# Keys normed, turned and stored inside the first projection, tile by tile

**Profiler page.** How to read it: one execution, slowest core, us unless ns; L and a number is a source line. 1 busy time by engine, 2 the same in 40 slices (tenths; PEclk the granted TensorE clock), 3 DMA queues, 4 the chain that set the end, 5 groups by cost and what they waited for, 6 DMA issues and landing times. The chain is left out here.

```text
span 4475.0 us, 52247 instructions
## 1 busy us (share of the span) xinstructions
PE 3904.7 (87%) x19882; PEld 3180.7 (71%) x19882; DVE 2178.5 (49%) x4270; ACT 1550.5 (35%) x2446; POOL 655.0 (15%) x530
## 2 busy tenths in 40 slices
PE   7779887898859867788888888989999999979999
PEld 4445454455448555687877787889999999958787
DVE  5528988988953584333333334344444444420200
ACT  2115555665635333333333332132222222221211
POOL 0000000000000003222222220011111111124443
PEclk9889998999979678788998889999999999989999
DMA  2242221121142201110111104312121111154433
GB/s 92 73 113 70 55 62 48 54 61 38 48 151 80 59 9 43 45 36 27 37 31 33 27 31 145 109 40 57 38 57 38 54 40 47 38 180 149 127 119 107
DMA packets 286923, 298.53 MB, mean 67 GB/s; under 512 B 33679, under 2 KB 231183, under 8 KB 281706
## 3 DMA queue, kind: packets, MB, share of 16 engines
q1 hardware_dynamic: 271678, 258.37, 20.2%
q0 software_dynamic: 2112, 20.97, 1.2%
q10 hardware_dynamic: 12944, 16.67, 1.1%
HBM read 202.15 MB, written 94.10 MB: 66 GB/s over the span
## 5 line engine op out<-in xcount | busy, mean ns | idle before, releaser
L531 PE MATMUL chan_p_g<-ht,chan_w 128*128 128x412 f32 (+1 forms) x1760 | 676.5, 528 | 63.3 <-ACT chan_flat L579 34.1
L942 PE MATMUL up_p_g<-ht_high,up_wh 128*128 128x412 f32 (+1 forms) x1760 | 617.9, 351 | 0.0
L942 PE MATMUL up_p_g<-ht_high,up_wl 128*128 128x412 f32 (+1 forms) x1760 | 615.5, 350 | 0.0
L942 PE MATMUL up_p_g<-ht_low,up_wh 128*128 128x412 f32 (+1 forms) x1760 | 615.4, 350 | 0.0
L531 PEld LDWEIGHTS chan_p_g<-ht,chan_w 128*128 128x128 f32 x1760 | 341.9, 197 | 309.4 <-issue 229.2
L963 ACT ACTIVATE up_pre<-up_p_g 128x412 f32<-128x412 f32 (+1 forms) x220 | 113.5, 516 | 739.0 <-PE up_p_g L942 739.0
L1341 ACT ACTIVATE chan_signed<-chan_sc,chan_trial 128x512 bf16<-128x512 f32 (+6 forms) x224 | 304.9, 1361 | 148.5 <-DVE chan_trial L1396 127.7
L942 PEld LDWEIGHTS up_p_g<-ht_high,up_wh 128*128 128x128 f32 x1760 | 331.7, 188 | 1.7 <-POOL up_wl L999 0.4
L942 PEld LDWEIGHTS up_p_g<-ht_low,up_wh 128*128 128x128 f32 x1760 | 331.5, 188 | 1.3
L942 PEld LDWEIGHTS up_p_g<-ht_high,up_wl 128*128 128x128 f32 x1760 | 331.4, 188 | 0.6
L1031 DVE TENSOR_SCALAR up_acc<-up_pre,up_taps 128x2048 f32<-128x2048 f32 x44 | 59.3, 1347 | 558.7 <-ACT up_pre L963 558.7
(11 more groups left out here) (561 smaller groups left out, 7104.0 us busy)
## 6 DMA issues: line engine op xcount, KB each, us to landing
down_a<-scratch_act SPq DMA_DIRECT2D x88, 512.0 KB, 3.7
scratch_act<-up_acc SPq DMA_DIRECT2D x22, 1028.0 KB, 5.2
up_w<-in_w_up SPq DMA_DIRECT2D x44, 512.0 KB, 6.4
chan_iq<-scratch_iq SPq DMA_DIRECT2D x28, 512.0 KB, 7.3
scratch_qkv<-chan_acc SPq DMA_DIRECT2D x12, 1028.0 KB, 4.6
mid_raw<-scratch_qkv SPq DMA_DIRECT2D x16, 768.0 KB, 5.4
chan_w<-in_w_in SPq DMA_DIRECT2D x22, 512.0 KB, 4.6
proj_x<-in_x_prompt SPq DMA_DIRECT2D x16, 512.0 KB, 3.7
```

Source lines behind the costliest of these rows:

```text
L531: last = pe.matmul(p_g[u % BANKS][:, 0:cols.stop - cols.start], weights[:, k, :], K.ht[:, k, cols], start=(k == 0), stop=(k == KD - 1))
L942: last = pe.matmul(p_g[u][:, 0:cols.stop - cols.start], wp[s][:, k, :], hp[:, k, cols], start=(k == 0 and m == 0), stop=(k == KD - 1 and m ...
```

**Timings so far.**

| | before |
|---|---|
| median of 3 runs | 4459.24 us (4457.6 to 4464.49) |
| profiled execution, time | 4476.26 us |
| profiled execution, span | 4475.0 us |
| PE busy | 3904.7 us (87%) |
| DVE busy | 2178.5 us (49%) |
| ACT busy | 1550.5 us (35%) |
| POOL busy | 655.0 us (15%) |
| mean granted TensorE clock | 0.917 |

**Task.**

```python
def rms_norm(x, gain):
    xf = x.astype(jnp.float32)
    y = xf * lax.rsqrt(jnp.mean(xf * xf, axis=-1, keepdims=True) + EPS)
    return (y * gain.astype(jnp.float32)).astype(x.dtype)

h = rms_norm(x, norm_mix[l])
proj = jnp.einsum('btd,de->bte', h, w_in[l])
qkv, z, a, b, dq, dk, dv, iq, ik, iw = jnp.split(proj, SPLIT_POINTS, axis=-1)
...
k = rms_norm(dk.reshape(bsz, t, DSA_KV_HEADS, HEAD_DIM), k_norm[l])
v = dv.reshape(bsz, t, DSA_KV_HEADS, HEAD_DIM)
```

**Patch.** The work of `keys` is put into the loop of `project`, one tile at a time, with stages that lag behind the projection: VectorE norms the keys of tile i-4 in its turn i and copies the transposed keys of tile i-6; GpSimd stages a normed tile; TensorE transposes tile i-5 after its matmuls of turn i. The stores to DRAM are issued from ScalarE's queue in quarters of four tiles, the three small ones of the samples from SyncE. The two PSUM buffers of the small columns become one, so that one bank is left for the transposed keys. The block `keys` is dropped, and the wait for all stores stands at the end of `project`.

```diff
--- before.py
+++ after.py
@@ -212,7 +212,7 @@
         yield 1.0
 
 
-def project(nc, K, x_prompt, x_sample, norm_mix, w_in):
+def project(nc, K, x_prompt, x_sample, norm_mix, w_in, k_norm, outs):
 
 
     RING = 4
@@ -224,11 +224,17 @@
         w_kv = c.sb("w_kv", [P, KD, 2 * KVH * HD])
         w_small = c.sb("w_small", [P, KD, SMALL])
         span, ge, diff = c.sb("span", [P, 256]), c.sb("ge", [P, 256]), c.sb("diff", [P, BUCKETS, QH])
+        sq = c.sb("sq", [P, KVH, HD])
+        k_stat = c.sb("k_stat", [P, 4, TILES, KVH])
+        k_gain = c.sb("k_gain", [P, HD])
+        st = [c.sb(f"st{b}", [P, 3, P]) for b in range(2)]
         p_t = [c.ps(f"t{b}", [P, KD, P]) for b in range(2)]
         p_kv = [c.ps(f"kv{b}", [P, 512]) for b in range(2)]
-        p_sm = [c.ps(f"sm{b}", [P, 512]) for b in range(2)]
+        p_sm, p_k = c.ps("sm", [P, 512]), c.ps("k", [P, 4, P])
         s_w, s_gain, s_sum, s_mean, s_root, s_inv, s_norm, s_turn, s_ht, s_mm, s_out, s_span, s_step = (
             c.sem(n) for n in "w gain sum mean root inv norm turn ht mm out span step".split())
+        s_k_step, s_k_mean, s_k_root, s_k_norm, s_k_high, s_k_out, s_st, s_k_turn, s_store, s_k_gain = (
+            c.sem(n) for n in "k_step k_mean k_root k_norm k_high k_out st k_turn store k_gain".split())
         s_load = c.sems("load", RING)
         rows = w_in.rearrange("(k p) n -> p k n", p=P)
         block = open_block(nc, stack, c)
@@ -242,23 +248,56 @@
             for t in range(TILES):
                 if t == 1:
                     sp.dma_start(gain[:, :], norm_mix.rearrange("(k p) -> p k", p=P), allow_slow_non_contiguous=True).then_inc(s_gain, 16)
+                if t == 2:
+                    sp.dma_start(k_gain[:, :], k_norm.rearrange("(o d) -> o d", o=1).broadcast_to([P, HD])).then_inc(s_k_gain, 16)
                 if t >= RING:
                     sp.wait_ge(s_turn, t - RING + 1)
                 if t < NT:
                     sp.dma_start(x[t % RING][:, :], x_prompt[t * P:(t + 1) * P, :]).then_inc(s_load[t % RING], 16)
                 else:
                     sp.dma_start(x[t % RING][0:DEC, :], x_sample).then_inc(s_load[t % RING], 16)
+            sp.wait_ge(s_out, TILES)
+            sp.dma_start(outs["s_idx"], K.small[0:DEC, NT, 2 * GH:2 * GH + ID]).then_inc(s_store, 16)
+            sp.dma_start(outs["s_v"], K.v[0:DEC, NT, :]).then_inc(s_store, 16)
+            sp.wait_ge(s_k_norm, TILES)
+            sp.dma_start(outs["s_k"], K.k[0:DEC, NT, :]).then_inc(s_store, 16)
+            sp.wait_ge(s_store, 16 * (3 + 5 * NT // 4))
 
         @block.gpsimd
         def _(pool):
             pool.iota(span[:, :], pattern=[[-1, 256]], base=P, channel_multiplier=1, allow_small_or_imprecise_dtypes=True).then_inc(s_span, 1)
+            for t in range(TILES):
+                pool.wait_ge(s_k_norm, t + 1)
+                if t >= 2:
+                    pool.wait_ge(s_k_turn, t - 1)
+                pool.tensor_copy(st[t % 2][:, 0:KVH, :], K.k[:, t, :].rearrange("p (g d) -> p g d", g=KVH))
+                for half in range(2):
+                    last = pool.tensor_copy(st[t % 2][:, KVH, half * ID:(half + 1) * ID], K.small[:, t, 2 * GH:2 * GH + ID])
+                last.then_inc(s_st, 1)
 
         @block.scalar
         def _(act):
             act.dma_start(w_kv[:, :, :], rows[:, :, C_K:C_IQ]).then_inc(s_w, 16)
             act.dma_start(w_small[:, :, 0:2 * GH], rows[:, :, C_AB:C_Q]).then_inc(s_w, 16)
             act.dma_start(w_small[:, :, 2 * GH:], rows[:, :, C_IK:D_IN]).then_inc(s_w, 16)
-            for i in range(TILES + 4):
+
+            def store_values(q):
+
+                part = slice(4 * q, 4 * q + 4)
+                prompt = lambda name: outs[name].rearrange("(t p) c -> p t c", p=P)[:, part, :]
+                act.wait_ge(s_out, 4 * q + 4)
+                act.dma_start(K.d_v[:, part, :], K.v[:, part, :]).then_inc(s_store, 16)
+                act.dma_start(prompt("p_v"), K.v[:, part, :]).then_inc(s_store, 16)
+                act.dma_start(prompt("p_idx"), K.small[:, part, 2 * GH:2 * GH + ID]).then_inc(s_store, 16)
+
+            def store_keys(q):
+
+                part, cols = slice(4 * q, 4 * q + 4), slice(q * 512, (q + 1) * 512)
+                act.wait_ge(s_k_norm, 4 * q + 4)
+                act.dma_start(outs["p_k"].rearrange("(t p) c -> p t c", p=P)[:, part, :], K.k[:, part, :]).then_inc(s_store, 16)
+                act.wait_ge(s_k_out, 4 * q + 4)
+                act.dma_start(K.d_kt[:, :, cols], K.kt[:, :, cols]).then_inc(s_store, 16)
+            for i in range(TILES + 7):
                 t = stage(i)
                 if t is not None:
                     act.wait_ge(s_load[t % RING], t // RING * 16 + 16)
@@ -274,13 +313,22 @@
                     act.wait_ge(s_mm, t + 1)
                     act.activation(K.k[:, t, :], p_kv[t % 2][:, 0:KVH * HD], ACT.Copy)
                     act.activation(K.v[:, t, :], p_kv[t % 2][:, KVH * HD:], ACT.Copy)
-                    act.activation(K.small[:, t, :], p_sm[t % 2][:, 0:SMALL], ACT.Copy).then_inc(s_out, 1)
+                    act.activation(K.small[:, t, :], p_sm[:, 0:SMALL], ACT.Copy).then_inc(s_out, 1)
+                    act.wait_ge(s_k_mean, t + 1)
+                    act.activation(k_stat[:, 2, t, :], k_stat[:, 1, t, :], ACT.Sqrt).then_inc(s_k_root, 1)
+                t = stage(i - 5)
+                if t is not None and t < NT and t % 4 == 3:
+                    store_values(t // 4)
+                t = stage(i - 7)
+                if t is not None and t < NT and t % 4 == 3:
+                    store_keys(t // 4)
 
         @block.vector
         def _(dve):
             dve.wait_ge(s_span, 1)
             near = Beside(near_bias(dve, Chain(dve, s_step), K, span[:, :], ge[:, :], diff[:, :, :]), BUCKETS - 1)
-            for i in range(TILES + 2):
+            step = Chain(dve, s_k_step)
+            for i in range(TILES + 7):
                 near.until((i - 2) / TILES)
                 t = stage(i)
                 if t is not None:
@@ -299,11 +347,38 @@
                     dve.wait_ge(s_turn, t + 1)
                     dve.tensor_tensor(K.ht[:, :, t * P:(t + 1) * P], p_t[t % 2][:, :, :],
                                       gain[:, :].unsqueeze(2).broadcast_to([P, KD, P]), ALU.mult).then_inc(s_ht, 1)
+                t = stage(i - 4)
+                if t is not None:
+                    k = K.k[:, t, :].rearrange("p (g d) -> p g d", g=KVH)
+                    if t == 0:
+                        dve.wait_ge(s_k_gain, 16)
+                    dve.wait_ge(s_out, t + 1)
+                    step(dve.tensor_tensor(sq[:, :, :], k, k, ALU.mult))
+                    step(dve.tensor_reduce(k_stat[:, 0, t, :], sq[:, :, :], AX.X, ALU.add))
+                    dve.tensor_scalar(k_stat[:, 1, t, :], k_stat[:, 0, t, :], 1.0 / HD, EPS, ALU.mult, ALU.add).then_inc(s_k_mean, 1)
+                    dve.wait_ge(s_k_root, t + 1)
+                    step(dve.reciprocal(k_stat[:, 3, t, :], k_stat[:, 2, t, :]))
+                    step(dve.tensor_tensor(k, k, k_stat[:, 3, t, :].unsqueeze(2).broadcast_to([P, KVH, HD]), ALU.mult))
+                    dve.tensor_tensor(k, k, k_gain[:, :].unsqueeze(1).broadcast_to([P, KVH, HD]), ALU.mult).then_inc(s_k_norm, 1)
+                t = stage(i - 6)
+                if t is not None:
+                    cols, out = slice(t * P, (t + 1) * P), p_k
+                    dve.wait_ge(s_k_turn, t + 1)
+                    if t < NT:
+                        dve.tensor_copy(K.ik2[:, cols], out[:, KVH, :]).then_inc(s_k_high, 1)
+                        dve.tensor_copy(K.kt[:, :, cols], out[:, 0:KVH, :])
+                        dve.wait_ge(s_k_high, t + 1)
+                        dve.tensor_tensor(K.ik2[ID:, cols], out[ID:, KVH, :], K.ik2[ID:, cols].bitcast(F32), ALU.subtract)\
+                           .then_inc(s_k_out, 1)
+                    else:
+                        dve.tensor_copy(K.vlast[:, :], K.v[:, NT, :])
+                        dve.tensor_copy(K.ktlast[:, :, :], out[:, 0:KVH, :])
+                        dve.tensor_copy(K.iklast[:, :], out[:, KVH, :]).then_inc(s_k_out, 1)
             near.rest()
 
         @block.tensor
         def _(pe):
-            for i in range(1, TILES + 3):
+            for i in range(1, TILES + 6):
                 t = stage(i - 1)
                 if t is not None:
                     pe.wait_ge(s_norm, t + 1)
@@ -321,94 +396,20 @@
                         pe.wait_ge(s_out, t - 1)
                     for k in range(KD):
                         pe.matmul(p_kv[t % 2][:, :], K.ht[:, k, t * P:(t + 1) * P], w_kv[:, k, :], start=(k == 0), stop=(k == KD - 1))
+                    if t:
+                        pe.wait_ge(s_out, t)
                     for k in range(KD):
-                        last = pe.matmul(p_sm[t % 2][:, 0:SMALL], K.ht[:, k, t * P:(t + 1) * P], w_small[:, k, :],
```

(15 more changed lines are left out.)

**Forecast.** TensorE was taken to set the projection's pace, at about 9.9 us a tile. Dropping the 41.5 us key block, less 6 us of transposes and a 14 us tail, saves 21.5: 4459.2 to about 4438 us, range 4428 to 4449.

**Effect.** The kernel now needs 0.74% less time.

The kernel with the change took 4427.9 us (median of 4 runs, 4419.63 to 4434.76) against 4458.42 us for the kernel before (4 runs, 4454.13 to 4464.49): ratio 0.9926, 95% interval 0.9910 to 0.9941. That is 30.5 us by the medians, and 26 to 40 us by the interval ((1 - 0.9941) and (1 - 0.9910) times 4458). The profiled execution of before, at 4476.26 us, lies outside its timed runs; 16 us of it are a delay that was seen in no other profile (see the experiments).

A forecast was written before the change was run, and what follows sets the result against it.

The forecast's parts named there:

- the key work needs about 3.4: VectorE, per tile of the projection: norm 2.2 us plus three copies of at most 0.41 us, fitting 4.1 us of idle time.
- the danger named: VectorE's order in the projection: 3.4 us added to each of 17 tiles, 58 us, about 4490 us; chance of slower 0.04.
- the tail: End of the projection: last quarter's stores, 2.2 MB at 152 GB/s, with the last tile's norm and turn, 14 us in all.
- the cost inside the stream: TensorE in the projection: three added transposes per tile, 0.39 us a tile, about 6 us over the tiles ahead of the last.
- 21.5 us foreseen: Whole kernel: net saving, 41.5 us of the dropped key block less 6 us of transposes and 14 us at the end.
- The estimate of 2.2 us for a tile's norm: VectorE in the projection: 1.1 us a tile in full passes becomes 2.2 in small instructions with a round trip to ScalarE.

**Why the prediction was too cautious.**

**The cause of the gain.** The block that normed and turned the keys by itself kept TensorE waiting for 41.5 us; now this work and its stores run beside the projection's matmuls, and only 13.9 us of it show. The next block's first load moved from 234.59 to 206.96 us, which is 27.6 us of the 30.5 us between the medians; the rest lies inside the interval of 26 to 40 us, and a second measurement gave 27.7 us by the medians. With 3.5 of the 8.9 MB of stores moved alone the kernel took 4456.2 us (first load 234.63 us), and with the key work moved but all stores issued at the end of the projection 4446.88 us (225.02 us), against 4457.39 us for the kernel before in the same measurement. So neither part is the cause by itself.

**What held.** The prediction said that TensorE sets the pace, that VectorE has 4.1 us of idle time a tile and the key work needs about 3.4, and that nothing behind changes. It named the load at 234.59 us as what the next block's matmuls wait for; they wait for the weights that the same queue loads next, which moved by 27.8 us with it. TensorE stayed busy for 60.00 of 60 us. VectorE's work grew by 18.62 us in 60 us, which is 3.0 us for each tile of 9.81 us. That it still has time left shows in its waits in after from 60 to 180 us:

```profile
DVE proj_sq L356 <- ACT small L316: 8.1, 13, 2.2
DVE proj_k_stat L360 <- ACT proj_k_stat L318: 3.5, 13, 0.3
```

Over 13 tiles it waited 8.1 us for the tile to be evicted, 0.6 us a tile, while TensorE has no wait at all from 60 to 195 us. So the danger named, 3.4 us added to each of 17 tiles, did not come, though only some 0.6 us of room were left.

**What failed: the tail, 14 us foreseen and 10.85 measured.** The step was the rate of the last stores. The prediction took 152 GB/s, the mean of an 80 us stretch that also held pauses and small loads; it called that a lower bound and still priced 2.2 MB with it, at 14 us. While the stores ran, 2 us windows showed 296 to 366 GB/s: by these windows 2.24 MB left between 198 and about 204.6 us, in 6.6 us, beside the norm and the turn of the last tiles. Beside this drain ran a chain: 5.4 us from the last eviction to the issue of the last store of transposed keys (196.11 to 201.53 us), and 3.5 us until that store had landed (about 205.0 us). The last 1.9 us, to 206.96 us, are the end of the block. In the kernel before the same store landed 3.0 us after its issue, so the other stores delayed it by some 0.5 us. Drain and chain thus ended within half a microsecond of each other, and no run tells which of the two would set the tail alone. The Trainium skill, page "DMA: Bandwidth & Descriptors", section Specifications, names about 358 GB/s as the limit of one core to HBM. The windows of after lie on both sides of it, and by that figure 2.2 MB are an estimated 6.1 us.

**What failed: the cost inside the stream, 6 us foreseen and 3.0 measured.** The prediction took 0.39 us a tile for three transposes, from a row in which eight took 1.04 us, and counted 16 tiles. The tile became 0.33 us longer, and 14 tiles have their transposes ahead of the last eviction: 14 times 0.33 = 4.6 us. And the projection's first 16 matmuls were faster, a thing that wasn't foreseen. Timeline rows of before, then of after:

```profile
31.12 8.97 PE L323 MATMUL proj_p_kv<-proj_w_kv,ht 128*128 128x512 f32 x16
```

```profile
31.30 7.58 PE L398 MATMUL proj_p_kv<-proj_w_kv,ht 128*128 128x512 f32 x16
```

These are 1.4 us, and 4.6 - 1.4 = 3.2 us agrees with the 3.0 measured. Over the six profiles taken, this group is 0.6 to 1.4 us shorter where the key work is inside the projection. The two misses, 3.15 and 3.0 us, make up the difference between 21.5 us foreseen and 27.6 us shown in the trace. With 27.6 us the forecast would have been 4431.6 us, inside its range of 4428 to 4449 us; that the median of 4427.9 us fell 0.1 us below the range and the second one of 4429.7 us inside it is scatter. The two terms were too large in either case.

**The small instructions.** The estimate of 2.2 us for a tile's norm, against 1.1 us a tile in passes over all tiles, was sound: the last tile's norm took 2.4 us (196.11 to 198.54 us). The same square in groups of one line, in before and in after (columns: line, engine, operation, names, shapes, count | busy us, mean ns | idle before):

```profile
L364 DVE TENSOR_TENSOR keys_sq<-k 128x4352 f32<-128x4352 f32 x1 | 4.7, 4693 | 23.8 <-PEq L137 23.8
```

```profile
L356 DVE TENSOR_TENSOR proj_sq<-k 128x256 f32<-128x256 f32 x17 | 7.2, 426 | 22.9 <-ACT small L316 22.9
```

A seventeenth of the pass would be 276 ns; the small one takes 426, so each costs 150 ns on top. The Trainium skill, page "VectorE: DVE Perf Modes", section on the TRN2 errata, says that VectorE's instructions on SBUF pay a fixed extra time each, whatever their size. The two rows agree with a fixed part, 150 ns more for each small instruction; how much of it is this extra time no run shows. It didn't matter here, as the time came from VectorE's pauses.

**What to carry to other kernels.**

A block that works tile by tile behind a block that makes the tiles can be put inside it, if the engine that sets the pace gets little more (here 0.33 us in 9.5) and the others have pauses as long as the work. Here its compute and its transfers both had to move: 3.5 of the 8.9 MB of stores by themselves were worth nothing, the compute by itself 9.6 us, both together 27.6. Price a drain by the rate while it runs (here 296 to 366 GB/s), not by the mean of a stretch (152), and look for the last tile's chain beside it.

**What was not expected of the hardware.**

- A wait of 10 us without a name. In one of two profiles of the kernel before, ScalarE stood still for 9.97 us near 1750 us, and the stage ended some 16 us later than in the other; the trace gives "remote" as what ended it. What it was stays open.
- The stage after that varies in length. From its first logits matmul to its last transpose it took 879.0 and 869.6 us in the two profiles of before, 879.0 and 871.8 us in the two of after, 869.5 us with only a part of the stores moved and 877.3 us with only the key work moved. So a scatter of some 10 us lies there with and without the change, and its cause stays open.
- The first 16 matmuls of the projection took 8.97, 8.81 and 8.61 us in the three profiles where the key block was kept and 7.58, 7.97 and 7.72 us in the three where it was dropped. Later groups of 16 take 7.03 us. In all six, TensorE had been idle for some 6 us just before, its first weight loads here start about 0.85 us apart and the later ones 0.43. The first load after the step from one to the other starts at 34.4 to 35.2 us with the key block and at 32.7 to 33.6 us without it. The windows from 30 to 32 us of before and of after:

```profile
30.00:32.00 2.00, 2.00 (x9) 1.48 (x8) 1.96 (x6) 0.00 (x0) 0.00 (x0) 1.00 0.00 0
30.00:32.00 2.00, 2.00 (x9) 1.64 (x8) 1.96 (x5) 0.00 (x0) 0.00 (x0) 0.50 0.00 0
```

  In after the granted clock is at its lower level, 1.2 GHz (0.50), and reaches 1.00 between 32 and 34 us, where the spacing of the loads changes too. In before, as in the other two with the key block, it stands at 1.00, 2.4 GHz, although the loads are just as far apart, so there the recorded clock doesn't tell the pace. Why TensorE gets faster sooner with the change stays open.
- An issue can be long. A 2 KB store took 6.66 us to issue on SyncE's queue in the kernel before, behind two bulk stores of 2 MB and 0.5 MB, and 6.44 us behind the same two where only the key work was moved. Behind stores of a quarter of that size it took 0.88 us, and in the kernel after, with none ahead on its queue, 0.29 us. Rows of before and after:

```profile
195.36 6.66 SPq L350 DMA_DIRECT2D out_s_idx<-small  x1
196.10 0.29 SPq L260 DMA_DIRECT2D out_s_idx<-small  x1
```
